# Gates of a recurrent block as fp32 matmuls on two row tiles, a weight ring of one depth, and a new order behind the loop

## What was changed

The gate weights of a block are packed as two tiles of 64 rows, one for each of its two 64-channel heads; each tile gives the r half and the i half of its head in one matmul, in plain fp32 on the unsplit columns, at the tile positions 0 and 64. In the loop the two tiles write different groups of banks; in the last two blocks they go half by half. ScalarE reads the result in quarters of 64 partitions (for the second head r and i stand swapped). The splits of columns and gate weights are gone, with them GpSimd's work in the loop. The running sum of log decays on VectorE is replaced by two more matmuls with the complement of the triangular matrix (`carry`), which turn the sums kept in the bank into the total. The gate weights have two buffers, the weight ring has five slots from the first unit, the order of work on every engine in and behind the loop is new, and the output `y` is stored as two contiguous pieces per partition from two queues.

```diff
-RING_RG = 3
-SLOT = [u % RING_RG if u < U_RGY else (0, 3, 4, 1, 2)[(u - U_RGY) % RING] for u in range(U_N)]
+SLOT = [u % RING for u in range(U_N)]
...
-        gsh, gsl = at("gla_g_sum_hi", D0, QK, F32R), new("gla_g_sum_lo", QK, F32R)
-        gs = at("gla_g_sum", D0 + 4 * QK, QK)
+        upto_r = new("not_later_rounded", QK, F32R)[:, 0:P]
+        tz_last = at("gla_softplus_last", D0, QK)
...
-        gw = new("rg_gate_weights", 2 * P)
-        top[0] -= 4 * 2 * P
-        gwl, gwh = new("rg_gate_weights_lo", 2 * P, F32R), new("rg_gate_weights_hi", 2 * P, F32R)
-        mask = at("causal_mask", top[0] - 4 * 4 * P, P, I32)
-        xch, xcl = (at(f"rg_xc_{n}", W0 + RING_RG * 4096 + TB * i, T, F32R) for i, n in enumerate(("hi", "lo")))
-        assert RING * 4096 <= RING_RG * 4096 + 2 * TB
...
+        def z_of(i):
+            return tz if i < NPT - 1 else tz_last
+
+        def gate_i(m):
+
+            return it7 if m == KB - 2 else it
...
+        def y_store(queue, i):
+            n = KB // 2 * ON
+            queue.wait_ge(y_done, i + 1)
+            queue.dma_start(O["y"][:, n * i:n * (i + 1)], YG[:, n * i:n * (i + 1)]).then_inc(y_stored, 16)
...
-                if before is None:
-                    if u >= U_RGY:
-
-                        sp.wait_ge(gate_mm, 2 * KB)
-                else:
+                if before is not None:
...
-            for i in range(2):
-                n = KB // 2
-                sp.wait_ge(y_done, i + 1)
-                sp.dma_start(O["y"][n * i:n * (i + 1)].rearrange("k p c -> p k c"), hd(YG[:, n * i * ON:n * (i + 1) * ON], n)).then_inc(y_stored, 16)
+            y_store(sp, 0)
...
             def gate_weights_load(m):
-                if m > 0:
-
-                    pool.wait_ge(gate_mm, 2 * m)
-                pool.dma_start(gw, I["rg_gates"][m]).then_inc(gw_loaded, 16)
-
-            def columns_split(m):
-
-                pool.wait_ge(xc_done, 3 * (m + 1))
-                pool.wait_ge(gate_mm, 2 * m)
-                nc.gpsimd.tensor_copy(xch, xc[m % 2]).then_inc(xcs_done, 1)
-                pool.wait_ge(xcs_done, 2 * m + 1)
-                nc.gpsimd.tensor_tensor(xcl, xc[m % 2], xch.bitcast(F32), ALU.subtract).then_inc(xcs_done, 1)
+                if m > 1:
+
+                    pool.wait_ge(gate_mm, 2 * (m - 1))
+                pool.dma_start(gw[m % 2], I["rg_gates"][m]).then_inc(gw_loaded[m % 2], 16)
...
-                if m == KB - 1:
-
-                    pool.wait_ge(k_mm, NPT)
-                    for t in range(TOKENS_FIRST // 2):
-                        tokens_load(t)
                 gate_weights_load(m)
-                if m == KB - 1:
-                    for t in range(TOKENS_FIRST // 2, TOKENS_FIRST):
-                        tokens_load(t)
-                if m < KB - 2:
-                    columns_split(m)
-                gate_weights_split(m)
+
+            pool.wait_ge(k_mm, NPT)
+            for t in range(TOKENS_FIRST):
+                tokens_load(t)
+            pool.wait_ge(gate_mm, 2 * KB - 2)
...
-            def gate(m, half):
-
-                if half == 0:
-                    pe.wait_ge(xcs_done, 2 * (m + 1))
-                    pe.wait_ge(gws_done, 2 * (m + 1))
-                    if m > 0:
-                        pe.wait_ge(ti_done, m)
-                    else:
-
-                        pe.wait_ge(ext_done, 3)
-                else:
-                    pe.wait_ge(tr_done, m + 1)
+            def row_tile(out, m, h, n):
+
+                r, c = slice(h * P // 2, (h + 1) * P // 2), slice(n * NW, (n + 1) * NW)
+                return mm(out[:, n], gw[m % 2][r], xc[m % 2][r, c], start=True, stop=True, tile_position=(h * P // 2, 0))
+
+            def gates_ready(m):
+                pe.wait_ge(xc_done, 3 * (m + 1))
+                pe.wait_ge(gw_loaded[m % 2], 16 * (m // 2 + 1))
+
+            def gates(m):
+
+                gates_ready(m)
+                if m == KB - 3:
+                    pe.wait_ge(g_done, NPT)
+                pe.wait_ge(ext_done, 2 * m + 6)
+                pe.wait_ge(tr_done, 2 * m)
+                pe.wait_ge(ti_done, 2 * m)
                 for n in range(3):
-                    c = slice(n * NW, (n + 1) * NW)
-                    ins = split_mm(bB[:, n], blk(gwh, half, P), blk(gwl, half, P), xch[:, c], xcl[:, c], True, True)
+                    for h, out in enumerate((bA, bB)):
+                        ins = row_tile(out, m, h, n)
+                        if n == 2:
+                            ins.then_inc(gate_mm, 1)
...
             def suffix(i):
 
                 if i == 0:
-                    pe.wait_ge(der_done, 8)
+                    pe.wait_ge(der_done, 10)
                 pe.wait_ge(gl_done, i + 1)
-                mm(b6, later_r, gh, start=True, stop=False)
-                ins = mm(b6, later_r, gl, start=False, stop=i == 0)
-                if i > 0:
-                    pe.wait_ge(gsum_done, 3 * i)
-                    mm(b6, ones_r, gsh, start=False, stop=False)
-                    ins = mm(b6, ones_r, gsl, start=False, stop=True)
-                ins.then_inc(R_mm, 1)
+                mm(b6, later_r, gh, start=i == 0, stop=False, skip_group_check=True)
+                mm(b6, later_r, gl, start=False, stop=True, skip_group_check=True).then_inc(R_mm, 1)
+
+            def carry(i):
+
+                pe.wait_ge(er_done, i + 1)
+                mm(b6, upto_r, gh, start=False, stop=False, skip_group_check=True)
+                mm(b6, upto_r, gl, start=False, stop=True, skip_group_check=True).then_inc(R_mm, 1)
...
-                    pe.wait_ge(ext_done, 2 * j - 1)
+                    pe.wait_ge(tr_done, 2 * j - 5)
+                    pe.wait_ge(ti_done, 2 * j - 5)
                 for k in range(KB):
                     rg_main(j, k)
+                    if k == 0 and j > 2:
+                        carry(j - 3)
                     if k == 0 and j == 2:
                         token_sums()
                     if k == (4 if j == 2 else 1):
                         zg(j - 2)
-                gate(j - 2, 0)
+                    if k == 3 and j == KB - 1:
+                        zg(NPT - 1)
                 suffix(j - 2)
-                keys(j - 2)
-                gate(j - 2, 1)
+                keys(j - 2, range(KB // 2))
+                gates(j - 2)
+                keys(j - 2, range(KB // 2, KB))
...
+            carry(NPT - 2)
+            keys(NPT - 1, range(KB // 2))
+            suffix(NPT - 1)
+            keys(NPT - 1, range(KB // 2, KB))
+            half_gate(KB - 2, 0)
+
             pe.wait_ge(xn_done, 4)
-
-            pe.wait_ge(ext_done, 2 * KB - 1)
             q(0)
-            pe.wait_ge(er_done, NPT - 1)
-            zg(NPT - 1)
-            keys(NPT - 1)
-            suffix(NPT - 1)
-            pe.wait_ge(g_done, NPT)
-            gate(KB - 2, 0)
             q(1)
+            half_gate(KB - 2, 1)
             q(2)
-            gate(KB - 2, 1)
             q(3)
             key(0)
+            half_gate(KB - 1, 0)
             key(1)
-            gate(KB - 1, 0)
             key(2)
             zown()
-            gate(KB - 1, 1)
+            half_gate(KB - 1, 1)
             key(3)
...
+            def row_half(h):
+                return slice(h * P // 2, (h + 1) * P // 2)
+
+            def tr_half(m, h):
+
+                act.wait_ge(gate_mm, 2 * m + 1 + h)
                 act.wait_ge(w_done, m)
-                a(view3(rt), bB, ACT.Tanh, scale=0.5, bias=d(0, m)).then_inc(tr_done, 1)
+                b, r = (bA if m < KB - 2 and h == 0 else bB), row_half(h)
+                a(view3(rt[r]), b[r], ACT.Tanh, scale=0.5, bias=d(0, m)[r]).then_inc(tr_done, 1)
+
+            def ti_half(m, h):
+
+                act.wait_ge(gate_mm, 2 * m + 1 + h)
+                if m == KB - 2:
+                    act.wait_ge(rgo_done, KB)
+                else:
+                    act.wait_ge(scan_done, min(m, KB - 2))
+                b, r, other = (bA if m < KB - 2 and h == 0 else bB), row_half(h), row_half(1 - h)
+                i = gate_i(m)
+                a(view3(i[r]), b[other], ACT.Tanh, scale=0.5, bias=d((1, 5)[h], m)[other]).then_inc(ti_done, 1)
 
             def kx_copy(c):
                 act.wait_ge(kx_mm, c + 1)
                 a(KX[c], banks[:, 3 + c % 3], ACT.Identity, scale=par("g1", c)).then_inc(kx_done, 1)
 
-            act.wait_ge(der_done, 8)
-            for j in range(2, KB + 2):
-                m, i = j - 2, j - 2
-                if j + 2 < KB:
-                    rg_hi(j + 2)
-                act.preload_act_table_set(TANH_EXP)
-                if j == KB:
-                    act.wait_ge(k_mm, NPT)
-                    q_copy(0)
-                if m < KB - 1:
-                    tr(m)
-                if i < NPT:
-                    act.wait_ge(R_mm, i + 1)
-                    act.wait_ge(kd_done, i)
-                    a(er, b6, ACT.Exp, scale=1.0 / 16).then_inc(er_done, 1)
-                if j == KB:
```

(197 more changed lines are left out.)

159 lines of the change are left out of this document (45 added, 114 removed).

## What the kernel has to compute

```python
D_MODEL = 1024; BATCH = 1; SEQ = 1024; DEPTH = 1; DEC_BATCH = 8; DEC_SEQ = 1
D_RNN = D_MODEL; RG_BLOCKS = 16; RG_BW = D_RNN // RG_BLOCKS; RG_CONV = 4; RG_C = 8.0
GLA_HEADS = 4; GLA_DK = 128; GLA_DV = 256; GLA_TAU = 16.0; GLA_CHUNK = 64; D_FF = 3 * D_MODEL; N_META = 16

def _rglru(x, h0, wa, ba, wx, bx, lam):
    B, T, _ = x.shape
    xf = x.astype(f32)
    xb = xf.reshape(B, T, RG_BLOCKS, RG_BW)
    r = jax.nn.sigmoid(jnp.einsum('btnc,ncd->btnd', xb, wa.astype(f32)).reshape(B, T, D_RNN) + ba.astype(f32))
    i = jax.nn.sigmoid(jnp.einsum('btnc,ncd->btnd', xb, wx.astype(f32)).reshape(B, T, D_RNN) + bx.astype(f32))
    log_a = -RG_C * r * jax.nn.softplus(-lam.astype(f32))
    a = jnp.exp(log_a)
    b = jnp.sqrt(-jnp.expm1(2.0 * log_a)) * (i * xf)
    b = b.at[:, 0].add(a[:, 0] * h0.astype(f32))
    _, h = lax.associative_scan(_lin_comb, (a, b), axis=1)
    return h.astype(x.dtype), h[:, -1].astype(x.dtype)

def _layer(x, rg_buf, h0, S0, ffn_buf, pad_left, p):
    xn = _rmsnorm(x, p['norm1_g'])
    z = jnp.einsum('btd,de->bte', xn, p['w_in'])
    rg_x, rg_y, q, k, v, g_lr, g_out, m_a, m_b = jnp.split(z, split_points, axis=-1)
    xc, new_rg_buf = _causal_dwconv(rg_x, rg_buf, p['rg_conv_w'], p['rg_conv_b'])
    h, hT = _rglru(xc, h0, p['rg_wa'], p['rg_ba'], p['rg_wx'], p['rg_bx'], p['rg_lambda'])
    ya = jnp.einsum('btc,cd->btd', h * jax.nn.gelu(rg_y), p['w_branch_a'])
    zg = jnp.einsum('btr,rk->btk', g_lr, p['gla_w_gate']) + p['gla_b_gate']
    log_alpha = (jax.nn.log_sigmoid(zg.astype(f32)) / GLA_TAU).reshape(B, T, GLA_HEADS, GLA_DK)
    o, S_T = _gla(qh, kh, vh, log_alpha, S0, pad_left)     # chunked gated linear attention
    o = o * lax.rsqrt(jnp.mean(o * o, axis=-1, keepdims=True) + EPS) * p['gla_norm_g'].astype(f32)
    o = o * jax.nn.silu(g_out.reshape(B, T, GLA_HEADS, GLA_DV).astype(f32))
    yb = jnp.einsum('btc,cd->btd', o.astype(x.dtype).reshape(B, T, V_DIM), p['w_branch_b'])
    x = x + jnp.einsum('btd,de->bte', jax.nn.sigmoid(m_a) * ya + jax.nn.sigmoid(m_b) * yb, p['w_out'])
    u = jnp.einsum('btd,df->btf', _rmsnorm(x, p['norm2_g']), p['w_ffn_up'])
    uc, new_ffn_buf = _causal_dwconv(u, ffn_buf, p['ffn_conv_w'], p['ffn_conv_b'])
    gate, val = jnp.split(uc, 2, axis=-1)
    x = x + jnp.einsum('btf,fd->btd', jax.nn.gelu(gate) * val, p['w_ffn_down'])
    return x, new_rg_buf, hT, S_T, new_ffn_buf
```

## Baseline

| | before |
|---|---|
| median of 3 runs | 545.76 us (543.83 to 546.17) |
| profiled execution, its own time | 544.56 us |
| its span, slowest core | 543.0 us |
| spans of the cores | 537.0 to 543.0 us |
| TensorE busy | 520.7 us (96%) |
| VectorE busy | 303.2 us (56%) |
| ScalarE busy | 249.5 us (46%) |
| GpSimd busy | 73.9 us (14%) |
| granted TensorE clock, mean of the slowest core | 0.994 |
| chain that ended last | PE 71%, DVE 14%, issue 6%, DMA 4%, ACT 3% |

### Its profile

One profiled execution on the slowest core, in us unless ns is written; L12 is line 12 of the kernel. 1 busy time (PEld: TensorE's weight loads), 2 busy tenths in 40 slices (PEclk: granted clock), 3 DMA queues, 4 the chain that ended last, 5 costly groups with the idle time before them and its releaser, 6 DMA issues.

```text
span 543.0 us, 10694 instructions; the slowest of 8 cores (537.0 to 543.0 us)
## 1 busy us (share of the span) xinstructions
PE 520.7 (96%) x3689; PEld 485.6 (89%) x3689; DVE 303.2 (56%) x558; ACT 249.5 (46%) x420; POOL 73.9 (14%) x75
## 2 busy tenths in 40 slices
PE   7999999999999879999999999999999999999992
PEld 6978898998999779888777999999999999999992
DVE  4879979999979978583324423011235555551111
ACT  5865658667676757642124213000245555552000
POOL 0285243251350241000000000000000000000000
PEclk9999999999999999999999999999999999999997
DMA  7913311011010489424244449999988999999873
GB/s 205 319 44 117 126 42 49 1 49 50 1 54 1 127 260 325 158 79 78 77 156 143 164 142 263 295 304 282 303 255 296 284 294 301 287 279 308 275 234 39
DMA packets 28132, 95.90 MB, mean 177 GB/s; under 512 B 3352, under 2 KB 5208, under 8 KB 28080
## 3 DMA queue, kind: packets, MB, share of 16 engines
q1 hardware_dynamic: 25392, 86.67, 51.7%
q0 software_dynamic: 2400, 7.94, 4.9%
q10 hardware_dynamic: 288, 0.61, 0.3%
HBM read 93.54 MB, written 1.71 MB: 175 GB/s over the span
## 4 chain that ended last, share of the span: by engine, by line
PE 71%; DVE 14%; issue 6%; DMA 4%; ACT 3%; DVEq 1%; SPq 0%; ACTq 0%
PE banks L703 42%; PE banks L527 7%; PE banks L529 7%; PE banks L528 7%; DMA w_raw<-in_w 3%; PE banks L826 3%; DVE rg_xc L1332 2%; DVE rg_mult L1496 2%; DVE rg_i_b L1489 1%; DVE rg_ext L1323 1%; DVE rg_i_b L1426 1%; PE banks L849 1%; DVE x_tokens_lo L1430 1%; PE banks L823 1%; DMA x_raw<-in_x 1%
## 5 line engine op out<-in xcount | busy, mean ns | idle before, releaser
L703 PE MATMUL banks<-xn,w_raw 128*128 128x131 f32 x768 | 87.1, 275 | 0.2 <-issue 0.2
L703 PEld LDWEIGHTS banks<-xn,w_raw 128*128 128x128 f32 x768 | 86.7, 189 | 0.3 <-issue 0.3
L703 PE MATMUL banks<-xn_own,w_raw 128*128 128x131 f32 (+1 forms) x640 | 81.8, 278 | 2.3 <-DMA w_raw<-in_w 2.3
L703 PEld LDWEIGHTS banks<-xn_own,w_raw 128*128 128x128 f32 x640 | 77.9, 190 | 4.6 <-issue 3.3
L527 PE MATMUL banks<-x_hi,w_hi 128*128 128x348 f32 x192 | 63.4, 330 | 1.8 <-DVE x_lo L1281 1.5
L528 PE MATMUL banks<-x_lo,w_hi 128*128 128x348 f32 x192 | 62.8, 327 | 0.0
L529 PE MATMUL banks<-x_hi,w_lo 128*128 128x348 f32 x192 | 62.5, 326 | 0.0
L703 PE MATMUL banks<-ffn_act,w_raw 128*128 128x129 f32 x384 | 44.0, 274 | 0.0
L703 PEld LDWEIGHTS banks<-ffn_act,w_raw 128*128 128x128 f32 x384 | 43.5, 191 | 0.0
L527 PEld LDWEIGHTS banks<-x_hi,w_hi 128*128 128x128 f32 x192 | 36.9, 192 | 3.2 <-issue 3.2
L528 PEld LDWEIGHTS banks<-x_lo,w_hi 128*128 128x128 f32 x192 | 37.1, 193 | 0.3
(11 more groups left out here) (293 smaller groups left out, 1034.9 us busy)
## 6 DMA issues: line engine op xcount, KB each, us to landing
w_raw<-in_w SPq DMA_DIRECT2D x154, 512.0 KB, 5.4
x_raw<-in_x SPq DMA_DIRECT2D x7, 522.0 KB, 11.2
x_tokens<-in_x_tokens POOLq DMA_DIRECT2D x7, 512.0 KB, 8.4
rg_gate_weights<-in_rg_gates POOLq DMA_DIRECT2D x8, 128.0 KB, 2.4
w_raw<-in_w SPq DMA_DIRECT2D x2, 384.0 KB, 8.5
xn_own<-in_x_own ACTq DMA_DIRECT2D x1, 592.0 KB, 4.5
x_own<-in_x_own POOLq DMA_DIRECT2D x1, 592.0 KB, 7.2
x_raw<-in_x SPq DMA_DIRECT2D x3, 174.0 KB, 4.5
```

The costliest lines, as they stand in the source:

```text
L703: ins = mm(out, blk(raw[s], k, P), rhs(k), start=first and k == 0, stop=last and k == KB - 1)
```

## Timing with the edit

Run time went down by 1.4%.

| | before | changed |
|---|---|---|
| median | 545.96 us | 538.04 us |
| ratio | | 0.9861 (95% interval 0.9816 to 0.9906) |
| profiled execution, its own time | 544.56 us | 536.93 us |
| spans of the cores | 537.0 to 543.0 us | 531.7 to 535.3 us |
| busy TensorE / VectorE / ScalarE / GpSimd | 520.7 / 303.2 / 249.5 / 73.9 us | 518.8 / 275.8 / 268.1 / 33.8 us |

The kernel is faster by 7.9 us, 1.4%. From the page of the changed kernel: the busy time of each engine (engine, busy us, share, instructions).

The account below looks back on a forecast made before the run. TensorE was taken to set the pace of the RG loop, busy 19.82 of 20 us. Terms -7 +1.2 +1 -3.5 +0.7 -2.5 = -10, less a little for new waits -8.5 us, gave 537.3 us, range 532.5 to 544.5.

Parts of the forecast that it names:

- What bounds the loop: Loop over the RG blocks: TensorE sets the pace, busy 19.82 of 20 us, VectorE close behind with 19.05.
- The price of the gates in the loop: Gates in the loop: three times 0.58 = 1.74 us per block for 2.9, 1.15 us less, 7 us over six blocks.
- ScalarE in the loop: Loop: four half-height tanh for two full ones, 2.3 us more per block, make ScalarE tight; +1 us added.
- The relief of VectorE and GpSimd: Loop: VectorE loses the running sum and the disturbance by GpSimd's splits, to fit a period of about 20.3 us.
- Half gates behind the loop: Last two blocks, half by half and one tile at a time: 1.74 for 1.45 us, +1.2 us in all.
- The waits behind the loop: Behind the loop: new order and deeper ring remove most of three TensorE waits, 1.60, 1.20 and 1.78 us; -3.5 us.
- a last pair of tanh: Behind the loop: the last tanh pair on ScalarE may give back 0.7 us.
- The ring: Behind the loop: the deeper ring, with the new order, shares the -3.5 us for three waits of TensorE.
- The store: Output at the end: rows of 2,064 bytes and two queues, for 516 bytes in one queue, estimated at -2.5 us.
- a discount for new waits: Whole kernel: the sum of -10 us taken down a little for new waits, to -8.5 us.
- The strongest way to the other side: Loop: serial row tiles, 3.5 us a block for 2.9, plus 1 us ScalarE stall per block; about 550 us; slower 0.08.

## Review

### Why the total was right, and which terms were not

**The main cause.** The kernel got faster by 7.9 us (545.96 to 538.04). The largest single piece is the loop over the RG blocks: its turn, from the start of one block's projection to the next, fell from 21.3 to 20.3 us on the mean, 4.7 us from projection 2 to projection 7 by the medians of the cores. The larger part of that is TensorE's own work, 20.97 to 20.3 us per turn. It fell because the two row tiles of the fp32 gates run at the same time: both tiles together (six matmuls of 348 columns) last 2.02 us, exactly as long as one tile alone (three matmuls). With a wait that makes the tiles serial the gates took 2.13 us more, the turn 2.13 us more (22.4 us), and the kernel was 0.46% slower than before the change. The smaller part is a wait for VectorE that had made three of the last four of these turns some 0.45 us longer and is gone: 1.3 of the four turns' 4.0 us. VectorE's work fell from 19.05 to 15.25 us in 20, and with a load put on GpSimd, which slows VectorE, the turn was 21.1 us again. The second piece is the tail: y now goes out in rows of 2,064 bytes from two queues and lands in 2.1 to 3.2 us in place of 3.2 to 7.6; the tail is 1.7 us shorter by the median core and 3.9 us between the slowest cores. The products of keys and tokens give 0.96 us more, which no run isolated. The stage behind the loop takes 0.95 us back.

**What bounds the loop.** The prediction said that TensorE sets the pace, busy 19.82 of 20 us, with VectorE close behind at 19.05. For the kernel before this was not quite so. The time missing from the 20 us is a wait for VectorE, which costs three of the four turns ahead of projection 7 some 0.45 us each (21.4 us in place of 20.97), and VectorE, busy 20.2 us of 21.4 in them, waited for no other engine: its list of work was the longer one. After the change the statement holds, 20.00 of 20 us. So the shorter gates could shorten these turns only together with VectorE's relief. What either gives without the other was not run.

**The price of the gates in the loop.** It put one fp32 matmul of 348 columns at 0.58 us from the price of one of 131 columns (0.218 us), three in a row at 1.74 us, the tiles side by side, and a turn at about 20.3 us. The turn was 20.3. The gates themselves take 1.96 us to the next work: the records follow each other every 0.29 us, which is the 0.58 per matmul, and some 0.2 us are lost at the change of form. The two half gates of before took 2.85 us, so the gates save 0.9 us per turn, not 1.15. The new order gives 0.2 us of it back, mostly in the keys, which it cuts in two (5.75 us in place of 5.55). That the turn came out at 20.3 all the same is the vanished wait for VectorE, which the prediction had not priced: this agreement is in part luck. The Trainium skill, "TensorE: Matmul & The Clock Gate", Part 3, says that matmuls on distinct row groups run concurrently and start about 4 ns apart. The trace agrees that they run concurrently; the first records of the two tiles start 6 to 7 ns apart, on every core and in every turn.

**ScalarE in the loop.** The prediction added 1 us in all because ScalarE's four half-height tanh make it tight. ScalarE did rise from 13.92 to 16.97 us in 20, but TensorE had no gap in the loop: this term was zero. The relief of VectorE and GpSimd was named as what must make the shorter period possible, and it turned out to be a condition and no side effect: with 9.3 us of idle subtractions per 20 put on GpSimd (its own work had been 6.1) the turn was 21.1 us again, as the three taps of the convolution took 5.01 us in place of 4.13. Those taps read two tensors from SBUF. The Trainium skill, "GPSIMD Engine Reference", Specifications, says that GpSimd's SBUF interfaces are shared with VectorE and contend with its instructions of two SBUF inputs; the run agrees, 0.88 us on 4.13.

**Half gates behind the loop.** Forecast +1.2 us for four of them (1.74 for 1.45 us). They take 1.95 us, because each pays the change of form: +2.0 us, 0.8 more than forecast.

**The waits behind the loop: the step that failed.** The prediction took 3.5 us off for three waits of TensorE (1.60 for VectorE, 1.20 for GpSimd, 1.78 for weights) and gave 0.7 back for a last pair of tanh. With the gates the stretch from projection 7 to the first product of keys and tokens should have become 2.8 us shorter (-1.15 for the gates of its turn, +1.2, -3.5, +0.7); it became 0.95 longer. The three waits did go. But ScalarE now has eight half-height tanh there, 1.13 us each, as long as the full ones were, and holds TensorE up by 0.4 to 0.7 us four times (the fourth shows where the clock did not fall); VectorE does so twice by 0.4 and 0.6 us; and on four of the eight cores the granted clock then fell to 0.50 for some 2 to 3 us. (In a second measurement of the same kernel it fell on two cores. With the load on GpSimd the waits for ScalarE were as long as 1.3 us and it fell on none: that the waits bring the clock down is not shown.) With six of these tanh cut to a third, which leaves out part of the gates, the stretch was 53.06 us in place of 55.2 to 56.05. The forecast had been 51.9; of the 1.2 us still missing the dearer half gates are 0.8. The prediction had seen that tanh of half height cost as much as full ones, and charged it once, at the last pair, and not at each place where TensorE waits for ScalarE.

**The ring.** It was credited with a part of one wait, 1.78 us. With the old ring under the new order the stretch from projection 7 to the first product was 5.1 us longer (60.47 us against 55.3), and 4.2 us on the one core whose granted clock did not fall to 0.50 in it. The new order lays the units of q and k closer together, so that its need of weights ahead is greater: order and ring are one change, and their terms cannot be added one by one from the old profile.

**The store.** Forecast -2.5 us; with the old store in the changed kernel the tail was 3.2 to 3.6 us longer, on one chip; between the two first traces it is 1.7 by the median core and 3.9 by the slowest.

**The sum.** Forecast -8.5 us after a discount for new waits, measured -7.9. The five turns up to projection 7 gave 1.0 us less than they had been put at (4.7 for 5.75), the stage behind them, which holds the sixth, was 3.7 us worse. Against that, the 1 us added for ScalarE was not needed, 1.5 us had been set aside for new waits, the tail of the slowest core was 1.4 us better and the products of keys and tokens 1 us better than zero. The total was met because misses of both signs nearly cancelled, and that is luck. The strongest way to the other side, serial tiles with a stall, was put at about 550 us; made serial by a wait, the kernel took 547.6, with no stall by ScalarE.

### What to carry to other kernels

Two small contractions of 64 rows on different row tiles cost one here, where they write different banks and the next engine can take both: the three-pass split in high and low parts is then dearer than plain fp32 (2.9 against 1.95 us here). Where only one tile is at work, the same form is the dearer one (1.95 against 1.45 us). Price an engine that reads by halves of partitions at the full time for each half, at every place where another engine waits for it; and when an order is tightened, look again at how far ahead the loads must run. An engine that is busy 95% of a stretch may be the one that sets it: look at who waits for whom before one is called the limit.

### What the runs showed of the hardware that was not expected

- The order of instructions does not make row tiles serial. With all three matmuls of one tile ahead of those of the other, the six took 2.71 us, not 3.9, and the tiles' first matmuls started 0.70 us apart, with records of the two tiles alternating from there on. The Trainium skill, "TensorE: Matmul & The Clock Gate", Part 3, calls matmuls strictly first in, first out, in start and end; read from the starts of the records, the third matmul of the first tile starts after the first one of the second tile and ends after it (each fp32 matmul leaves two records), and the measurement decides.
- The same wait of TensorE of 0.7 us among half gates on one tile was followed by a granted clock of 0.50 on four of eight cores in one execution and on two in another; with it, sixteen records of 148 columns took 3.89 us in place of 2.28. What decides it no run shows.
- Two issues of 258 KB in rows of 516 bytes from one queue took up to 7.6 us to land, two in rows of 2,064 bytes from two queues 3.2 at most; the scatter between cores shrank with it (tail 6.75 to 10.56 us before, 5.13 to 6.20 after).
